# Statistics and root at the stage borders of a two-block kernel, redistributed over the engines

### What does this kernel compute?

```python
def layer_norm(x, g, b):
    xf = x.astype(jnp.float32)
    mu = jnp.mean(xf, axis=-1, keepdims=True)
    var = jnp.mean(jnp.square(xf - mu), axis=-1, keepdims=True)
    y = (xf - mu) * lax.rsqrt(var + LN_EPS)
    return (y * g.astype(jnp.float32) + b.astype(jnp.float32)).astype(x.dtype)
...
def swiglu(x, w_gu, w_down):
    g, u = jnp.split(x @ w_gu, 2, axis=-1)
    return (jax.nn.silu(g) * u) @ w_down
...
for i in range(DEPTH_2):
    x = layer_norm(DEEPNORM_ALPHA * x + 0.5 * swiglu(x, ffn_w_gu[i, 0], ffn_w_down[i, 0]), ln_g[i, 0], ln_b[i, 0])
    # y = attention (i = 0) or pooling mixer (i = 1)
    x = layer_norm(DEEPNORM_ALPHA * x + y, ln_g[i, 1], ln_b[i, 1])
    x = layer_norm(DEEPNORM_ALPHA * x + 0.5 * swiglu(x, ffn_w_gu[i, 1], ffn_w_down[i, 1]), ln_g[i, 2], ln_b[i, 2])
```

### What does the change do?

- In the last panel of a border's stage the products are ordered bank by bank instead of half by half. `half_used` is counted for the first half when the last bank has taken its second chunk.
- GpSimd adds the blocks 0 to 5, VectorE adds block 6 before it takes up the last bank, and TensorE sums two blocks (the sum, and block 7). Mean and squares go to two banks, in matmuls of 256 columns each.
- The square of the mean is ScalarE's, from PSUM. `Sqrt` and the reciprocal become `Ln` and `Exp` with scale -0.5.
- The mean is subtracted by VectorE, from PSUM, not by GpSimd; GpSimd's bias adds wait until all eight blocks have been rounded. In the last norm the bias is added by ScalarE, and the output leaves in four transfers instead of two.

```diff
         @block.gpsimd
...
-                for b in range(1, BANKS):
+                for b in range(1, 6):
                     if b > 1:
-                        pool.wait_ge(S["norm_part"], 3 * k + b - 1)
+                        pool.wait_ge(S["norm_part"], 5 * k + b - 1)
+                    if b >= BANKS:
+                        pool.wait_ge(S["squares"], KD * n + b + 1)
...
-                for m in range(KD):
-                    pool.tensor_tensor(xb[:, m, :], xb[:, m, :], st[:, 0, :], ALU.subtract)\
-                        .then_inc(S["norm_centred"], 1)
...
         @block.tensor
...
+                if each is not None:
+
+                    pe.wait_ge(panel_lo, 2 * q + 1)
+                    for b in range(BANKS):
+                        for c in range(4):
+                            if b == 0 and c == 2:
+                                pe.wait_ge(panel_lo, 2 * q + 2)
+                            last = product(b, c)
+                            if b == BANKS - 1 and c % 2:
+                                last.then_inc(half_used, 1)
+                            elif c == 3:
+                                last.then_inc(each, 1)
+                    return
...
+                if stage in NORMED:
+
+                    for m in range(2):
+                        if m:
+                            pe.wait_ge(S["squares"], KD * (n + 1))
+                        else:
+                            pe.wait_ge(S["norm_whole"], NORMED.index(stage) + 1)
+                        both = XS[:, KD - 1, :, :] if m else part[:, :, :]
+                        if mean:
+                            pe.matmul(banks[:, b, 0:T], mean_w[:, :], both[:, 0, :], start=m == 0, stop=m == 1)
+                        last = pe.matmul(banks[:, b + 1, 0:T], mean_w[:, :], both[:, 1, :], start=m == 0, stop=m == 1)
...
         @block.scalar
...
+            def border_root(n, mean, stage_name):
+
+                if mean:
+                    act.wait_ge(S["stat_sums"], n + 1)
+                    act.activation(st[:, 3, :], banks[:, stat_bank(stage_name), 0:T], ACT.Square).then_inc(S["stat_mean"], 1)
+                act.wait_ge(S["stat_var"], n + 1)
+                act.activation(st[:, 1, :], st[:, 1, :], ACT.Ln).then_inc(S["stat_log"], 1)
+                act.wait_ge(S["stat_log"], n - 1)
+                act.activation(st[:, 2, :], st[:, 1, :], ACT.Exp, scale=-0.5).then_inc(S["stat_root"], 1)
...
         @block.vector
...
                         for b in range(BANKS):
+                            if b == BANKS - 1:
+                                k = NORMED.index(name)
+                                vec.wait_ge(S["norm_part"], 5 * (k + 1))
+                                vec.wait_ge(S["squares"], KD * (k + 2) + 7)
+                                vec.tensor_tensor(part[:, :, :], part[:, :, :], XS[:, 6, :, :], ALU.add)\
+                                    .then_inc(S["norm_whole"], 1)
                             bank_post(s, g, G, b, new_x)
...
+                def centred(m):
+                    vec.tensor_tensor(xb[:, m, :], xb[:, m, :], banks[:, stat_bank(stage_name), 0:T], ALU.subtract)\
+                        .then_inc(S["norm_centred"], 1)
...
+                if mean:
+                    centred(0)
+                    centred(1)
+                if k:
+                    vec.wait_ge(S["stat_root"], k + 2)
                 for m in range(KD + 1):
...
                         scaled(m)
-                    if m:
-                        (lo if operand else biased)(m - 1)
+                    if mean and m + 2 < KD:
+                        centred(m + 2)
+                    if m and operand:
+                        lo(m - 1)
```

More of the change, by code:

```diff
@@ L266, in two_blocks @@
             "v_folded v_log rest_rows rest_cols rest_taken dt_got silu_done mix_sum "
-            "squares stat_sums stat_var stat_root stat_mean norm_part norm_centred norm_y norm_hi norm_lo norm_x "
+            "norm_whole stat_log squares stat_sums stat_var stat_root stat_mean norm_part norm_centred norm_y norm_hi norm_lo norm_x "
             "ident_r_ready "
@@ L298, in stat_bank @@
                 return {"x": 3, "v": 7}[stage]
-            return BANKS * (FIRST_GROUP[INDEX[stage] + 1] % 2)
+            return BANKS * ((FIRST_GROUP[INDEX[stage] + 1] - 1) % 2)
         def by_group(t):
@@ L400, in _ @@
                 refill(q // RAW, q % RAW)
[L402 to L406, removed]
+            for g in range(4):
+                sp.wait_ge(S["norm_x"], KD * 5 + 2 * (g + 1))
+                two = slice(2 * g, 2 * g + 2)
+                sp.dma_start(out[:, two, :], xb[:, two, :]).then_inc(S["x_stored"], 16)
+            sp.wait_ge(S["x_stored"], 64)
         @block.gpsimd
@@ L500, in _ @@
                 add_first_group(4 + i)
-                pool.wait_ge(S["stat_mean"], i + 1)
-                pool.wait_ge(S["stat_sums"], 5 + i)
-                for m in range(KD):
-                    pool.tensor_tensor(xb[:, m, :], xb[:, m, :], st[:, 0, :], ALU.subtract)\
-                        .then_inc(S["norm_centred"], 1)
+                if i < 5:
+                    pool.wait_ge(S["norm_lo"], KD * (4 + i))
                 for m in range(KD if i < 5 else 0):
-                    pool.wait_ge(S["norm_lo"], KD * (3 + i) + m + 1)
                     at = COLS["ln_b"] + KD * i + m
@@ L517, in products, with product @@
             def products(group_u, q, panel_slot, operand, k, starts, stops, chunks=range(4), ready=None, each=None):
+                def product(b, c):
+                    acc = banks[:, BANKS * group_u + b, 0:T]
+                    at = c * CHUNK + b * P
+                    kk = k + c - chunks[0]
+                    if ready is not None and b == 0:
+                        ready(kk + 1)
+                    pe.matmul(acc, w_lo[:, panel_slot, at:at + P], operand[:, kk, 0, :],
+                              start=starts and c == chunks[0], stop=False)
+                    pe.matmul(acc, w_hi[:, panel_slot, at:at + P], operand[:, kk, 1, :], start=False, stop=False)
+                    return pe.matmul(acc, w_hi[:, panel_slot, at:at + P], operand[:, kk, 0, :],
+                                     start=False, stop=stops and c == chunks[-1])
+                if each is not None:
[10 more added lines that the diff above has]
+                    return
                 for half in range(2):
@@ L641, in stats @@
                 b = stat_bank(stage)
[L642 to L653, removed]
+                if stage in NORMED:
[8 more added lines that the diff above has]
+                        last = pe.matmul(banks[:, b + 1, 0:T], mean_w[:, :], both[:, 1, :], start=m == 0, stop=m == 1)
+                    last.then_inc(S["stat_sums"], 1)
+                    return
+                for m in range(KD):
+                    pe.wait_ge(S["squares"], KD * n + m + 1)
+                    last = pe.matmul(banks[:, b, T:2 * T], mean_w[:, :], sq[:, m, :], start=m == 0, stop=m == KD - 1)
                 last.then_inc(S["stat_sums"], 1)
@@ L1015, in squares_post @@
                 if by_bank(s, g):
+                    act.preload_act_table_set("natural_log_exp_and_others")
                     for b in range(BANKS):
@@ L1244, in _ @@
             stage("out", squares_post)
-            root(2)
+            border_root(2, False, "out")
             norm_rounded(1, ev8, mod[:, 24:32])
@@ L1248, in _, with layer_norm @@
             stage("ff2", squares_post)
-            root(3)
+            border_root(3, False, "ff2")
             norm_rounded(2, xb, None)
             norms = [3]
-            def layer_norm(last=False):
-                root(norms[0] + 1)
+            def layer_norm(stage_name, last=False):
+                border_root(norms[0] + 1, True, stage_name)
+                at = COLS["ln_b"] + KD * (norms[0] - 3)
                 if not last:
-                    at = COLS["ln_b"] + KD * (norms[0] - 3)
                     norm_rounded(norms[0], xb, cols[:, at:at + KD])
+                else:
+                    for m in range(KD):
+                        act.wait_ge(S["norm_y"], KD * norms[0] + m + 1)
+                        act.activation(xb[:, m, :], xb[:, m, :], ACT.Identity, bias=cols[:, at + m:at + m + 1])\
+                            .then_inc(S["norm_x"], 1)
                 norms[0] += 1
@@ L1265, in feed_forward @@
                 stage(f"down{i}", squares_post)
-                layer_norm(last)
+                layer_norm(f"down{i}", last)
             feed_forward(0)
@@ L1292, in _ @@
             stage("att_out", squares_post)
-            layer_norm()
+            layer_norm("att_out")
             feed_forward(1)
@@ L1302, in _ @@
             stage("pool_out", squares_post)
-            layer_norm()
+            layer_norm("pool_out")
             feed_forward(3, last=True)
@@ L1431, in variance @@
                 if mean:
-                    vec.tensor_copy(st[:, 0, :], banks[:, b, 0:T]).then_inc(S["stat_mean"], 1)
```

(35 more changed lines are left out.)

### What did one profiled run look like?

One profiled execution on the slowest core, in us unless ns is written; L12 is line 12 of the kernel. 1 busy time (PEld: TensorE's weight loads), 2 busy tenths in 40 slices (PEclk: granted clock), 3 DMA queues, 4 the chain that ended last, 5 costly groups with the idle time before them and its releaser, 6 DMA issues.

```text
span 1779.4 us, 31000 instructions
## 1 busy us (share of the span) xinstructions
PE 1652.6 (93%) x12776; PEld 1587.1 (89%) x12776; DVE 1024.5 (58%) x1236; ACT 812.1 (46%) x1043; POOL 205.0 (12%) x185
## 2 busy tenths in 40 slices
PE   6999999998998999999998878999899998789996
PEld 4888899987898999899988867999799997779996
DVE  6555568535567655555556546554655557665545
ACT  6554456544345543444443435444444434344442
POOL 1000000233211001000013004000310013130002
PEclk9899899998999999999999989999999999899998
DMA  8554464422254455455544413555344553335550
GB/s 341 224 216 162 143 236 166 143 95 72 101 204 147 180 179 187 147 184 187 190 166 143 165 30 136 182 179 184 141 173 182 189 183 126 118 135 178 184 189 24
DMA packets 42108, 289.65 MB, mean 163 GB/s; under 512 B 4810, under 2 KB 6986, under 8 KB 7456
## 3 DMA queue, kind: packets, MB, share of 16 engines
q1 hardware_dynamic: 41120, 284.37, 44.4%
q0 software_dynamic: 896, 3.94, 0.6%
HBM read 285.15 MB, written 3.15 MB: 162 GB/s over the span
## 4 chain that ended last, share of the span: by engine, by line
PE 85%; DVE 9%; ACT 3%; issue 2%; DMA 1%; POOL 0%; SPq 0%; DVEq 0%; ACTq 0%; POOLq 0%
PE banks L532 20%; PE banks L534 20%; PE banks L535 20%; PE banks L623 5%; PE banks L626 5%; PE banks L625 5%; DVE w_lo L1327 2%; PE banks L653 2%; ACT w_hi L969 2%; PE banks L602 1%; DVE st L1443 1%; PE banks L603 1%; DMA raw<-in_panels 1%; DVE XS L1452 1%; PE banks L810 1%
## 5 line engine op out<-in xcount | busy, mean ns | idle before, releaser
L1327 DVE TENSOR_TENSOR w_lo<-raw,w_hi 128x1024 fp32r<-128x1024 f32 x538 | 676.7, 1269 | 618.7 <-ACT w_hi L969 614.0
L969 ACT ACTIVATE w_hi<-raw 128x1024 fp32r<-128x1024 f32 x538 | 564.4, 1057 | 635.4 <-PE banks L535 471.3
L532 PE MATMUL banks<-H,w_lo 128*128 128x256 f32 x2048 | 586.1, 286 | 49.1 <-DVE H L1460 36.9
L534 PE MATMUL banks<-H,w_hi 128*128 128x256 f32 x2048 | 585.1, 286 | 0.0
L535 PE MATMUL banks<-H,w_hi 128*128 128x256 f32 x2048 | 583.3, 285 | 0.0
L532 PEld LDWEIGHTS banks<-H,w_lo 128*128 128x128 f32 x2048 | 393.6, 192 | 54.2 <-issue 52.5
L535 PEld LDWEIGHTS banks<-H,w_hi 128*128 128x128 f32 x2048 | 394.0, 192 | 0.0
L534 PEld LDWEIGHTS banks<-H,w_hi 128*128 128x128 f32 x2048 | 394.0, 192 | 0.0
L534 PE MATMUL banks<-HH,w_hi 128*128 128x256 f32 x960 | 270.8, 282 | 0.0
L532 PE MATMUL banks<-HH,w_lo 128*128 128x256 f32 x960 | 270.6, 282 | 0.0
L535 PE MATMUL banks<-HH,w_hi 128*128 128x256 f32 x960 | 270.1, 281 | 0.0
(11 more groups left out here) (247 smaller groups left out, 1671.1 us busy)
## 6 DMA issues: line engine op xcount, KB each, us to landing
raw<-in_panels SPq DMA_DIRECT2D x269, 1024.0 KB, 4.8
bias_rows<-rev POOLq DMA_DIRECT2D x1, 2048.0 KB, 11.6
XS<-in_x_t SPq DMA_DIRECT2D x1, 1024.0 KB, 11.6
near<-bias_rows POOLq DMA_DIRECT2D x8, 128.0 KB, 2.9
out_t<-XS SPq DMA_DIRECT2D x2, 512.0 KB, 2.9
ws<-in_ws_t POOLq DMA_DIRECT2D x1, 512.0 KB, 7.3
cols<-in_cols SPq DMA_DIRECT2D x1, 180.0 KB, 2.4
wdt<-in_wdt POOLq DMA_DIRECT2D x1, 128.0 KB, 6.7
```

What stands on the lines that cost most here:

```text
L532: pe.matmul(acc, w_lo[:, panel_slot, at:at + P], operand[:, kk, 0, :], start=starts and c == chunks[0], stop=False)
L534: pe.matmul(acc, w_hi[:, panel_slot, at:at + P], operand[:, kk, 1, :], start=False, stop=False)
L969: act.activation(w_hi[:, sl, w], raw[:, r, w], ACT.Copy).then_inc(panel_hi, 1)
L1327: vec.tensor_tensor(w_lo[:, sl, w], raw[:, r, w], w_hi[:, sl, w], ALU.subtract).then_inc(panel_lo, 1)
```

### What were the times without the change?

| | |
|---|---|
| median of three runs | 1778.41 us |
| profiled execution | 1781.18 us, span 1779.4 us, mean granted clock 0.959 |
| TensorE busy | 1652.6 us (93%) |
| VectorE busy | 1024.5 us (58%) |
| ScalarE busy | 812.1 us (46%) |
| GpSimd busy | 205.0 us (12%) |
| chain that ended last | PE 85%, DVE 9%, ACT 3%, issue 2%, DMA 1% |
| TensorE's waits for the normed operand at borders | 49.9 us in all, 9 times |

### What did the forecast say?

TensorE was taken to bound the kernel, waiting at borders. Costs of 6 to 15 and 7 to 8 us, less 4.7 at down3, gave 8 to 18 us longer, taken as 12: 1790 us, range 1770 to 1804.

### Faster or slower?

The kernel now needs 0.95% more time.

The changed kernel takes 1802.72 us (median of 12 runs, 1792.77 to 1807.25) against 1784.61 us for the kernel before (12 runs in the same sessions). The ratio is 1.0095, 95% interval 1.0075 to 1.0115: slower by 17 us (1784.61 x 0.0095). The profiled execution took 1797.85 us.

A forecast was written before the change was run, and what follows sets the result against it.

The forecast's parts named there:

- the late release of half a panel: Ahead of the statistics: bank-by-bank order releases the half about 2.1 us later, so the split ends 1.7 us after the products.
- The saving behind the statistics: From statistics to next products: five short steps take 4.3 us for 6.4, saving 2.1; 1.4 where there is no mean.
- The end: At down3, no split ahead: 2.3 us saved in statistics, 1.8 in root, about 0.6 in the tail, 4.7 in all.
- the statistics' own clock: After the additions, four matmuls run at full or half speed and end at 7.6 to 9.4 us, against 4.3.
- each border with a mean: Net of later statistics and shorter norm: 1.2 to 3.0 us worse, five times, 6 to 15 us.
- the two without: At the two borders without a mean: about 3.5 to 4 us worse each, 7 to 8 us together.
- The way to a faster end: At seven borders, statistics mid-pause keep the clock up; some 2.5 us lost after each restart go away, 17 us, about 1771.

### Why was the prediction right on direction and range, and too low on size?

**What made it slower.** A border is a place where the next stage needs the normed sum of all blocks; TensorE sums x and squares there (the statistics), and stands idle until the norm is done. There are eight, and two of them (out, ff2) need no mean. The change was 17 us slower because two paths ahead of the statistics became longer at seven borders, and the larger part is the late release of half a panel. With the last panel's products ordered bank by bank, its first half is given back 6 matmuls before the end instead of 24. ScalarE's and VectorE's split of the panel two ahead (into its rounded part and the rest) waits for that half and stands in program order ahead of the last group's sums. After down0 VectorE therefore began the sums 1.9 us behind the start of the last product instead of 0.2 us ahead of it, and the new path behind them (square, two GpSimd additions of 1.3 us, one VectorE addition of 0.7 us) let TensorE stand still for 6.0 us. With the whole change kept and only that split moved behind the sums, the kernel took 1771.31 us instead of 1802.72, 0.9922 of the kernel before, and TensorE waited 0.97 us instead of 6.0 for the statistics after down0.

**This cause was predicted, step by step.** Counted from the end of the products after down0, I had the sums beginning at 1.7 us, block 4 squared at 2.6, GpSimd done at 5.2, VectorE's addition at 6.0 and the last square at 6.8. The profile has 1.6, 2.5, 5.2, 6.0 and 6.7.

**What each part costs.** With the bank-by-bank order alone put into the kernel before, the gaps at the borders (from the start of a stage's last product to the first of the next) summed to 103.1 us, against 90.6 before and 108.0 with the whole change. With the whole change but the old order of products they summed to 96.7; there TensorE still waited 3.88 us after down0 for the additions, and most statistics ran at the lower clock. So the order costs 12.5 us on the kernel before and 11.3 within the change, and the rest of the change 6.1 and 4.9: in the gaps the two add up. The times agree less well: 1802.54 us (ratio 1.0097) for the order alone, as much as the whole change, and 1792.09 us (1.0049) for the rest alone. The profile of the order alone has 8.5 us outside the gaps that the kernel before has not, 6.3 of them at the lower TensorE clock, 3.4 of these in code that the two kernels share. That its time equals that of the whole change does not follow from the gaps, and why the clock was lower there is open.

**The saving behind the statistics was right where there is a mean.** From the start of the last statistics matmul to the next product it went from 7.1 us (11.06 less 3.98) to 4.9 us (14.37 less 9.44) after down0, 2.2 us saved for 2.1 predicted; at the two borders without a mean it was 1.1 us for 1.4. `Ln` and `Exp` took 0.42 us each in place of a root of 0.42 and a reciprocal of 1.75 us. The profile shows one table load of 1.28 us, ahead of the squares, and none between `Ln` and `Exp`. The Trainium skill, "ScalarE: Activation LUTs", section "Table sets: the hidden batching unit", says that one set holds both functions; the trace agrees.

**The end gained a little more than predicted.** From the last product on down3 it took 13.48 us for 18.77, 5.3 us saved for 4.7: 2.0 up to the end of the statistics (2.3 predicted), 3.3 behind them (2.4 predicted).

**The step that was too small: the statistics' own clock.** I let the statistics "run at full or half speed and end at 7.6 to 9.4 us", 1.6 to 3.4 us from the addition on, and took a sum of 12 us, near the middle of 8 to 18. After down0 they took 3.8 us and ended at 9.8 us, outside these bounds: all eight records ran at 1.2 GHz. At the other six borders they did too, but for the end of the last one at three; the granted clock fell 2.4 to 5.1 us behind the start of the last product, and the statistics began at 6.3. Thus each border with a mean cost 2.5 to 3.3 us more (15.1 in all, for 6 to 15), the two without cost 3.3 and 4.4 (7.6, for 7 to 8), and the borders together came to 22.7 less 5.3, 17.4 us, where I took 12. The measured ratio gives 17 us.

**The number itself.** 1790 us was built on 1778.41 us, the median of three runs of the kernel before; over twelve runs it is 1784.61. So of the 12.7 us between forecast and measurement 6.2 come from the base.

**The way to a faster end did not come.** Statistics in the middle of the pause did not keep the clock up. After down0 TensorE restarted at the lower clock and had it for about as long as before: the 6.3 us from the restart had a mean granted clock of 0.65, which is 4.4 us at 0.5 and the rest at 1; before, 6.3 us had 0.60, which is 5.0 us. Over the seven borders the trace has 32.5 us at 1.2 GHz behind the restarts, for 30.5 before; half of it, 15 to 16 us, is what the lower clock costs there, where I had 17 us to be won. (The 1771 us given for this way do not follow from its terms: 1790 less 17 is 1773.)

### What carries over to other kernels?

Giving results out earlier by reordering an engine's work can give its inputs back later. Ask which instruction waits for that release, and what stands behind it in the same engine's program. Here the work that is needed two panels from now belonged behind the sums that the critical path waits for: moving it there took the kernel from 1802.72 to 1771.31 us. And count a shortened step at the clock that it will run at: the statistics shrank from ten matmul records of 512 columns to eight of 256, and after down0 they took 3.8 us for 4.3, as the clock had fallen during the longer way to them.

### What did the runs show of the hardware that I had not expected?

GpSimd's addition of 128 x 512 and VectorE's subtraction of 128 x 1024 from SBUF slow each other. Alone the first takes 1.29 us and the second 1.23 us. Together, after the first group of down3 in the kernel before, timeline of VectorE and GpSimd:

```profile
1738.22 3.76 DVE L1327 TENSOR_TENSOR w_lo<-raw,w_hi 128x1024 fp32r<-128x1024 f32 x2 [2.13 <-ACT w_hi L969]
1742.15 2.07 DVE L1327 TENSOR_TENSOR w_lo<-raw,w_hi 128x1024 fp32r<-128x1024 f32 x1 [0.16 <-ACT w_hi L969]
...
1738.75 4.38 POOL L486 TENSOR_TENSOR part<-part,XS 128x512 f32<-128x512 f32 x2
```

Two subtractions take 3.76 us instead of 2.5 and two additions 4.38 us instead of 2.6. The Trainium skill, "SBUF — State Buffer", section "SBUF: two separate sides", says that the two engines share a pair of ports, used by a VectorE instruction with two inputs in SBUF against a GpSimd one that reads SBUF, and that one holds it for a whole instruction while the other waits; 3.76 us is close to two subtractions and one addition (3.75 us), so the trace agrees. With the split moved behind the sums, four additions at att_out, begun while VectorE subtracts, took 7.07 us instead of the 5.2 of four undisturbed ones, and the partial sum was that much later.

The clock's fall is not the same at each border of one profile: with the pause the same to the hundredth of a microsecond (3.88 us), it came after four statistics matmuls at one border and ahead of all eight at another, and made gaps of 11.09 and 12.23 us (whole change, but products half by half; after down1 and after down0).

Products do not always follow each other at the same rate, though the granted clock is 1.00. In the kernel before 845 matmul records lie in the 100 us from 1110 on and 836 in the 100 us from 1310 on, 118.7 and 120.0 ns from start to start; within one stretch of products between two borders the rate does not change. It makes 2.0 us of 190, and the five profiles have it in none to three such stretches. What sets it is open.

The clock ahead of the first border is also not the same for the same code: from 15 to 65 us its mean was 0.86 in the profiles of the kernels before and after, and 0.80 in those of the three other kernels, which compute the same up to there.
